# Hybrid linear-attention, retention and ConvFFN block: the side slabs' high parts move from GpSimd to ScalarE

### What is the reference?

```
h = rmsnorm(x);  p = h @ W_in            # columns for GLA, retention and two gates
GLA:        4 heads, chunks of 64, gated decay inside and between chunks -> W_gla_out
retention:  4 heads, rotary q and k, decay gamma_h^|n-m|, chunks of 64   -> W_ret_out
m = sigmoid(a_gla) * y_gla + sigmoid(a_ret) * y_ret
x = x + rmsnorm(m @ W_mix)
u = causal_dwconv(rmsnorm(x) @ W_up);  x = x + rmsnorm((gelu(u_gate) * u_val) @ W_down)
```

### Which lines change?

The high part of a side slab in linear attention and retention is made by ScalarE, with an `activation` Copy, and no longer by GpSimd with an addition of zero. The low part stays where it was in GpSimd's queue and waits for `hi_split`. ScalarE also waits for the high part before (`hi_split` >= n), so that the count stays in order. In linear attention the copy stands behind the Exp of heads 1 and 3, in retention behind `values_hi` of steps 0, 4, ..., 28, the last of them for slab `SL_SIDE` + 26. In `gla_pool` the `log_a_lo` of head 0 now waits for `k_end` where it waited for the high part. Slabs before `SL_SIDE` + 3 and from `SL_YGLA` + 3 on are split by GpSimd as before.

```diff
@@ -1369,18 +1369,13 @@
             sp.wait_ge(sem["slab_ready"], n - RING + 1)
             load_slab(sp, n, n % RING, DOWN_SKIP if n >= SL_DOWN else SIDE_SKIP)
 
-        def split_slab(pool, n):
-
-            slab_part_hi(pool, n)
-            slab_part_lo(pool, n)
-
-        def slab_part_hi(pool, n):
+        def slab_part_hi(act, n):
 
             j = n % RING
-            pool.wait_ge(raw_in[j], 16 * (n // RING + 1 + BLOCK_LOADS))
-            pool.wait_ge(sem["mm_half"], 2 * n - 2 * RING + 2)
-            nc.gpsimd.tensor_tensor(w_hi[:, j, :], w_raw[:, j, :],
-                                    zero_col[:, :].to_broadcast((P, D)), ALU.add).then_inc(sem["hi_split"], 1)
+            act.wait_ge(raw_in[j], 16 * (n // RING + 1 + BLOCK_LOADS))
+            act.wait_ge(sem["mm_half"], 2 * n - 2 * RING + 2)
+            act.wait_ge(sem["hi_split"], n)
+            nc.scalar.activation(w_hi[:, j, :], w_raw[:, j, :], ACT.Copy).then_inc(sem["hi_split"], 1)
 
         def slab_part_lo(pool, n):
 
@@ -1520,6 +1515,7 @@
                 if t + 1 < NT:
                     log_a_hi(act, 2 * t + 2)
                 decay(4 * t + 1)
+                slab_part_hi(act, SL_SIDE + 2 * t + 3)
                 if t:
                     side_evict(act, 4 * t)
                     rstd(t - 1, 1)
@@ -1530,6 +1526,7 @@
                 decay(4 * t + 2)
                 side_evict(act, 4 * t + 1 if t else 2)
                 decay(4 * t + 3)
+                slab_part_hi(act, SL_SIDE + 2 * t + 4)
                 if t:
                     side_evict(act, 4 * t + 2)
                 if t + 1 < NT:
@@ -1591,12 +1588,13 @@
                         nc.gpsimd.tensor_tensor(k_end[:, h, CHUNK:], decay_half(b, E_BLOCKS - 1), key[:, CHUNK:],
                                                 ALU.mult).then_inc(sem["g_kend"], 1)
                     n = SL_SIDE + 2 * t + 3 + h // 2
-                    (slab_part_lo if h % 2 else slab_part_hi)(pool, n)
+                    if h % 2:
+                        slab_part_lo(pool, n)
                     if h < 2 and t + 1 < NT:
                         if h:
                             pool.wait_ge(sem["slab_ready"], n + 1)
                         else:
-                            pool.wait_ge(sem["hi_split"], n + 1)
+                            pool.wait_ge(sem["g_kend"], e + 1)
                         log_a_lo(2 * t + 2 + h)
                         pool.wait_ge(sem["g_la_lo"], 2 * t + 3 + h)
 
@@ -2007,8 +2005,8 @@
                                         ret_q[:, h, :].unsqueeze(1).to_broadcast((P, 2, P)),
                                         ALU.mult).then_inc(sem["r_qd"], 1)
                 if e % 4 == 0 and e < RS - HEADS:
-                    split_slab(pool, SL_SIDE + 19 + e // 4)
-            split_slab(pool, SL_SIDE + 26)
+                    slab_part_lo(pool, SL_SIDE + 19 + e // 4)
+            slab_part_lo(pool, SL_SIDE + 26)
 
         def ret_act(act):
             act.wait_ge(sem["r_tab_in"], 64)
@@ -2047,6 +2045,8 @@
                     keys(e)
                 if e < RS - 1:
                     values_hi(e)
+                if e % 4 == 0:
+                    slab_part_hi(act, SL_SIDE + 19 + e // 4)
                 if e:
                     rstd(e - 1)
                 if e == RS - 2:
```

### What does the profiler show before the change?

The page is one execution under the profiler, slowest core; times in us unless marked ns, Lnnn a source line. Parts: engine busy times, 40 slices in busy tenths (PEclk is TensorE's granted clock), DMA queues, the critical chain, the costliest instruction groups (busy, mean ns, idle before and its releaser), DMA issues. The chain is left out here.

```text
span 2242.9 us, 27933 instructions
## 1 busy us (share of the span) xinstructions
PE 2192.8 (98%) x10354; PEld 1815.0 (81%) x10354; DVE 1297.4 (58%) x1576; ACT 713.0 (32%) x1151; POOL 1441.7 (64%) x950
## 2 busy tenths in 40 slices
PE   8999999999999999999998999999999999999998
PEld 7888888889878888887775888878777888887886
DVE  7422222222536666668888434224768777779988
ACT  4323333321222222212223211014544444444444
POOL 5787777766456555479774468880889999972000
PEclk9999999999999999999999999999999999999999
DMA  4233333333372334266666556643222222247463
GB/s 181 94 122 103 106 106 110 111 103 107 118 245 94 127 123 132 85 193 176 186 179 191 193 201 231 225 157 129 75 69 85 84 85 85 84 161 237 158 221 127
DMA packets 182709, 314.14 MB, mean 140 GB/s; under 512 B 13168, under 2 KB 93296, under 8 KB 182576
## 3 DMA queue, kind: packets, MB, share of 16 engines
q1 hardware_dynamic: 182432, 312.30, 42.6%
q10 hardware_dynamic: 144, 0.07, 0.0%
HBM read 222.14 MB, written 90.18 MB: 139 GB/s over the span
## 5 line engine op out<-in xcount | busy, mean ns | idle before, releaser
L433 PE MATMUL psum<-act_hi,w_hi 128*128 128x512 f32 x1272 | 505.7, 398 | 3.4 <-POOL w_lo L3392 1.2
L435 PE MATMUL psum<-act_hi,w_lo 128*128 128x512 f32 x1272 | 497.5, 391 | 0.0
L434 PE MATMUL psum<-act_lo,w_hi 128*128 128x512 f32 x1272 | 496.7, 391 | 0.0
L433 PEld LDWEIGHTS psum<-act_hi,w_hi 128*128 128x128 f32 x1272 | 239.9, 189 | 53.6 <-POOL w_lo L3392 2.5
L435 PEld LDWEIGHTS psum<-act_hi,w_lo 128*128 128x128 f32 x1272 | 239.6, 188 | 51.1
L434 PEld LDWEIGHTS psum<-act_lo,w_hi 128*128 128x128 f32 x1272 | 240.0, 189 | 47.0
L467 POOL TENSOR_TENSOR w_hi<-w_raw,zero_col 128x1024 fp32r<-128x1024 f32 x53 | 108.7, 2051 | 171.8 <-PE psum L435 153.8
L470 POOL TENSOR_TENSOR w_lo<-w_raw,w_hi 128x1024 fp32r<-128x1024 f32 x53 | 144.9, 2734 | 4.1
L1074 POOL TENSOR_TENSOR w_lo<-w_raw,w_hi 128x512 fp32r<-128x512 f32 x80 | 105.4, 1317 | 64.9 <-ACT w_hi L1032 64.9
L433 PE MATMUL psum<-w_hi,act_hi 128*128 128x512 f32 (+1 forms) x384 | 139.7, 364 | 1.7 <-POOL w_lo L470 1.4
L435 PE MATMUL psum<-w_hi,act_lo 128*128 128x512 f32 (+1 forms) x384 | 139.3, 363 | 0.0
(11 more groups left out here) (357 smaller groups left out, 5098.9 us busy)
## 6 DMA issues: line engine op xcount, KB each, us to landing
w_raw<-in_w_stream SPq DMA_DIRECT2D x181, 512.0 KB, 4.4
proj_scratch<-stage SPq DMA_DIRECT2D x40, 512.0 KB, 5.2
r_x<-proj_scratch SPq DMA_DIRECT2D x64, 256.0 KB, 3.7
w_raw<-ffn_scratch SPq DMA_DIRECT2D x55, 256.0 KB, 2.9
value_scratch<-stage SPq DMA_DIRECT2D x24, 512.0 KB, 3.6
proj_scratch<-side_out SPq DMA_DIRECT2D x48, 256.0 KB, 2.4
ffn_scratch<-u_lin_v SPq DMA_DIRECT2D x22, 512.0 KB, 6.1
w_raw<-ffn_scratch SPq DMA_DIRECT2D x22, 512.0 KB, 4.4
```

The lines of the kernel that those rows point to most:

```text
L433: nc.tensor.matmul(o, s_hi, m_hi, start=start, stop=False)
L434: nc.tensor.matmul(o, s_hi, m_lo, start=False, stop=False)
L435: return nc.tensor.matmul(o, s_lo, m_hi, start=False, stop=stop)
```

### How fast was the old version?

| | |
|---|---|
| time, median of 3 runs | 2244.36 us (2241.41 to 2245.22) |
| profiled execution: its own time | 2244.74 us |
| profiled execution: span from first to last instruction | 2242.9 us, 27933 instructions |
| mean granted TensorE clock | 0.994 |
| linear attention in the trace | about 660 to 965 us |
| retention in the trace | about 965 to 1235 us |

### Faster or slower?

Slower: a run takes 1.0% more time than it did.

The changed kernel takes 2267.68 us (median; 2264.59 to 2268.97, 6 runs), the kernel before 2244.13 us on the same chips: ratio 1.0104, 95% interval 1.0093 to 1.0115. It is 23.5 us slower; the forecast was 19.1 us slower (2263.5 less 2244.4; its own sum is 19.2), in the same direction and by the same chain. The profiled execution has a span of 2265.2 us, 22.3 more than the one of before.

What follows compares the result with a forecast made beforehand. PE, busy 98% of the span, bounds the kernel; in retention a chain of ScalarE, GpSimd and PE stops it. Terms 8.0 (through step 5) + 1.7 (second clock fall) + 9.5 (steady blocks) = 19.2 on 2244.4: 2263.5 us, range 2254 to 2277.

Steps and rivals of the forecast that it cites:

- Linear attention, 0 us: Linear attention: 16 copies of 1.06 us fit ScalarE's idle 1.67 us, and GpSimd's time was free; cost 0.
- The chain: Retention: from the end of values_hi through copy, low part and rotary work to PE's next step, 7.76 us, or 8.2.
- Step 0 to 1: Retention's first split: PE's step 1 starts at 994.63 instead of 988.63, 6.0 us later.
- Steady blocks: Retention steps 8, 12, 16, 20, 24: PE's next step is delayed 1.9 us each, 9.5 us for five.
- Tail, queues, copy of step 28: Load and store queues and retention's last copy: cost 0; everything behind retention moves with PE.
- signs named ahead: Profile, retention: seven GpSimd waits for w_hi, about 9 us in step 0; PE waits near 6, 4 to 5, five of 1.5 to 2.
- the clock: PE's granted clock falls behind the stops at steps 1 and 5, 1.7 us each; none counted behind the five later stops.
- Step 4 to 5: Retention's second split: PE's step 5 starts 8.6 us later in all, including 1.6 for the lower clock; 8.0 after the next step.
- the sign that I named: Profile, middle of retention: VectorE's r_pt_lo without its 2.48 us cases.
- Rival (a): Retention: same chain, but the clock falls at all seven stops, 8.5 us more: 2272, up to 2277 us; chance 0.22.
- Rival (b): Retention: fewer GpSimd slab instructions free VectorE's splits, if GpSimd stays ahead; 8 us gained, 2236 us; chance 0.05.
- Rival (c): Retention: blocked, but VectorE and PE catch up in the tail, steady blocks under 1 us: 2249 to 2254 us; chance 0.08.

Runs made afterwards that it cites:

- retention only: Against the kernel before, only the eight high parts of retention go to ScalarE; those of linear attention stay on GpSimd: 2265.86 us, ratio 1.0098.
- first copy early: Against the changed kernel, only ScalarE's first retention copy (step 0) moves to the end of linear attention: 2257.45 us, ratio 1.006.
- copies in pieces: Against the changed kernel, each of retention's eight copies is made in eight pieces of 128 columns, a dose of 7.6 us: 2271.49 us, ratio 1.0125.
- low part later: Against the changed kernel, GpSimd's low parts in retention come three steps later, ScalarE's copies stay in place: 2240.72 us, ratio 0.9984.
- copies early: Against the changed kernel, ScalarE's retention copies come three steps earlier, the first at the end of linear attention: 2241.12 us, ratio 0.9984.

### Why was the prediction right, and where its sizes were off?

*Linear attention, 0 us:* right, 0.01 us of PE time and a ratio of 1.0002 by itself.

*The chain, 7.76 us from the end of values_hi, 8.2 with the slower product:* in step 0 that end is 987.19 and PE starts at 994.61, 7.42 later; in step 4 it is 1017.86 and PE starts at 1025.79, 7.93 later; in the five steady blocks it is 7.97 each time, with one product at 1.73.

*Step 0 to 1:* +6.0 forecast, +5.98 measured. So close a hit is partly luck: the chain was 0.34 us shorter than forecast, and PE's step 0 began 0.32 us later (985.51 against 985.19).

*Steady blocks:* 1.9 each forecast, 1.96 measured (the delay grows from 11.80 to 21.61 in five); values_hi ends 1.66 us after the transposes, as forecast, and 1.66 + 7.97 less 7.68 is 1.95.

*Tail, queues, copy of step 28:* forecast 0, measured 0.7 in the profiled execution, all of it behind retention, and not followed further. Most signs named ahead came: seven waits for w_hi, 8.6 us in step 0, seven waits of PE, five at 1.8.

*The step that was mis-sized is the clock.* I took a fall at 1.7 us, from 5 us at 0.66. The stop there was 2.12 us. Behind these stops of 5.50 and 5.06 us a fall costs 2.6 and 2.4 us: PE stays at 0.50 for a whole 5 us stretch. The first is 1.0 us more than the 1.6 in the step 4 term, the second 0.7 more than its own.

*Step 4 to 5* came out at +10.0, not +8.6: 1.0 is that fall, 0.2 the chain (7.93 for 7.76), and 0.2 is VectorE. The two collisions that I had priced did go, but others came, which the first and third of these lines of the changed kernel show:

```profile
1005.70 1.28 DVE L2078 TENSOR_TENSOR r_pt_lo<-r_pt,r_pt_hi 128x128 fp32r<-128x128 f32 x1
...
1013.22 0.29 DVE L2078 TENSOR_TENSOR r_pt_lo<-r_pt,r_pt_hi 128x128 fp32r<-128x128 f32 x1
...
1019.02 2.38 DVE L2078 TENSOR_TENSOR r_pt_lo<-r_pt,r_pt_hi 128x128 fp32r<-128x128 f32 x1
```

At 1013.22 the split takes its shortest time, where it had taken 1.88 us, and with the splits around it VectorE gets back 3.8 us, not 3.4. A step earlier, at 1005.70, it runs beside rotary products, and VectorE is 0.6 us slower there than before. At 1019.02 it runs beside the low part of 1018.88. That is later than values_hi(4) (1017.23), so it is no part of what made it late, but such a split comes back in every block: the sign that I named, no such cases in the middle, did not appear.

Of the 4.3 us between the forecast 19.2 and the measured 23.5, 1.4 are in step 4 to 5, 0.7 in the second fall, 0.3 in the five blocks, 0.7 behind step 31; 1.2 are between the difference of the two spans (22.3) and that of the medians.

*Rival (a), the clock falls at all seven stops:* it did not at 1.78 us, fifteen times in fifteen (changed kernel, retention only, first copy early). The copies in pieces show how near it was: 0.6 us more and it falls three times in five.

*Rival (b), VectorE is set free:* the mechanism is real, its condition was not met. With the condition put right (low part later, copies early) the kernel gains 3.6 and 3.2 us, not the 8 that I gave. In retention itself they gain more, 3.8 and 6.5 us, though waits for r_ogb and r_onb stay; with the copies early the next stage, waiting for act_lo, takes 2.8 of them back. The rule cited there (the Trainium skill, "SBUF — State Buffer", "Who interferes with whom") agrees with the trace of the changed kernel: all twenty splits of 1.25 us or more run beside an instruction of GpSimd, and the shortest take 0.29.

*Rival (c), absorbed in the tail:* not for the change itself, whose 21.6 us at step 31 stay; but 3.3 of 7.6 us of the dose were absorbed just there.

### What carries over to other kernels?

When one half of a producer pair moves to another engine, the half that stays becomes a wait at the head of an in-order queue; look at what stands behind it and who needs that, before looking at the busy times. Here 24 high parts of 1.9 us taken off GpSimd (its busy time fell by 42 us) cost 23.5 us, and the same instructions with the low part three steps later, or the copies three steps earlier, gained 3 to 4. Price each new stop of PE twice, once as idle time and once as the clock behind it, and give the second a range: here it was 1.9 to 2.6 us behind stops of 4.6 to 6.1 us, and 1.5 us or nothing behind stops of 2.38. And when a stage becomes faster, look at what the next one will then wait for.

### What did the hardware show that was not expected?

- The cost of a fall of PE's clock is no constant, and not ordered by the stop. In the changed kernel it was 2.6 and 2.4 us behind 5.50 and 5.06 us of idle time; with the retention half alone 2.2 and 2.5 behind 5.51 and 4.60; with the first copy early 2.2 behind 5.08; with the copies in pieces 1.9 and 2.0 behind 6.14 and 5.11. Behind 2.38 us it was 1.5 us in the first, third and fifth case and nothing in the two between, with the same work around them; behind 1.78 us nothing in fifteen cases. What tells the 2.38 us cases apart was not found.
- Short copies on ScalarE overlap. Eight of 128 columns in a row took 1.70 us, though one alone lasts 0.3, so that they start 0.20 us apart; one of 1024 took 1.06. The chain became 0.60 us longer by them.

```profile
987.40 1.70 ACT L1380 ACTIVATE w_hi<-w_raw 128x128 fp32r<-128x128 f32 x8
```

- GpSimd blocked did not mean VectorE undisturbed: r_pt_lo had a median of 1270 ns in the changed kernel, 717 before, though GpSimd did less.
